# The modulation sums of the first mixer made by VectorE in half groups instead of GpSimd

## The diff under test

For the eight groups closed in the first mixer, VectorE makes the sums: for each half of a group it reads the four loaded chunks with a multiply-add per chunk (`mod_half_group`), alternating between two accumulators, and GpSimd only issues the next loads. The 16 halves stand at ten places of VectorE's order. TensorE closes the groups behind units 4 to 9 and twice behind unit 2 of the output projection. VectorE's `gate_finish` of the first mixer moves behind the second group norm. From the ninth of these groups on, GpSimd makes the sums as before.

```diff
@@ -89,7 +90,9 @@
     FIRST_PE = [1, 4]
     FIRST_ORDER = [1, 0, 2, 3, 4, 5]
 
-    MIX_SUMS = [1, 3, 4, 5, 7, 8]
+
+    MIX_DVE = 8
+    MIX_SUMS = [4, 5, 6, 7, 8, 9]
 
     with ExitStack() as ctx:
         def sem(name):
...
@@ -167,6 +170,7 @@
         ti = place("ti", [P, 2, T])
         tt = place("tt", [P, 2, T])
         ta = place("ta", [P, 2, T])
+        mod_acc2 = place("mod_acc2", [P, MC])
 
         ysq = at("ysq", [P, J, T], F32, gates_at)
         head_x = at("head_x", [P, J, TT, 2, HD], F32, gates_at + 4 * J * T)
...
@@ -278,6 +282,7 @@
         mod_first_in = [sem(f"mod_first_in{g}") for g in range(FIRST)]
         mod_step = sem("mod_step")
         mod_part = sem("mod_part")
+        mod_half = sem("mod_half")
         mod_mm = sem("mod_mm")
         mods_ready = sem("mods_ready")
         aa_ready = sem("aa_ready")
...
@@ -511,11 +516,12 @@
 
                 q = n - FIRST
                 steps = [0]
+                own = q - MIX_DVE
 
                 def step(ins):
                     steps[0] += 1
                     ins.then_inc(mod_part, 1)
-                    pool.wait_ge(mod_part, q * 7 + steps[0])
+                    pool.wait_ge(mod_part, own * 7 + steps[0])
 
                 for h in range(2):
                     part = mod_buf[:, h]
...
@@ -574,8 +580,12 @@
             for h in range(2):
                 mod_load(0, FIRST, h)
             gate_loads(0)
-            mod_groups(0, FIRST, MG)
-            mod_groups(1, 0, FIRST)
+            for q in range(MIX_DVE):
+
+                m, g = divmod(FIRST + q + 1, MG)
+                for h in range(2):
+                    pool.wait_ge(mod_half, 2 * q + h + 1)
+                    mod_load(m, g, h)
 
             pool.wait_ge(lo_done, U_UP + 1)
             mod_groups(1, FIRST, MG)
...
@@ -1081,6 +1091,28 @@
                                                              in1=acc, op0=ALU.mult, op1=ALU.add)
                     ins.then_inc(mod_step, 1)
 
+            def mod_half_group(s):
+
+                q, h = divmod(s, 2)
+                acc = (mod_acc, mod_acc2)[q % 2]
+                if h == 0:
+
+                    dve.wait_ge(mod_mm, FIRST + q)
+                else:
+                    dve.wait_ge(mod_half, s)
+                dve.wait_ge(mod_loaded[h], q * 16 + 16)
+                for k in range(KH):
+                    scalar = silu_c[:, KH * h + k:KH * h + k + 1]
+                    if h == 0 and k == 0:
+                        ins = nc.vector.tensor_scalar(acc[:], mod_buf[:, h, k], scalar, None, ALU.mult)
+                    else:
+                        ins = nc.vector.scalar_tensor_tensor(out=acc[:], in0=mod_buf[:, h, k], scalar=scalar, in1=acc[:],
+                                                             op0=ALU.mult, op1=ALU.add)
+                    if k < KH - 1:
+                        link(ins)
+                    else:
+                        ins.then_inc(mod_half, 1)
+
             def mod_finish(m):
 
                 dve.wait_ge(mod_mm, (FIRST, FIRST + 8, 4 * MG, 4 * MG)[m] + 1)
...
@@ -1266,6 +1298,13 @@
                     nc.vector.tensor_tensor(y_lo[:, J * half + j], y[:, j], y_hi[:, J * half + j].bitcast(F32),
                                             ALU.subtract).then_inc(yl_done, 1)
 
+                halves = iter(range(2 * MIX_DVE if l == 0 else 0))
+
+                def mod_halves(n):
+                    for s in itertools.islice(halves, n):
+                        mod_half_group(s)
+
+                mod_halves(1)
                 conv_lru(0)
                 split(u0 + 2)
                 conv_lru(1)
...
@@ -1275,21 +1314,28 @@
                 to_v(0)
                 scans(0)
                 split(u0 + 4)
+                mod_halves(2)
                 to_v(1)
                 scans(1)
+                mod_halves(2)
                 split(u0 + 5)
                 conv_sc(0)
+                mod_halves(1)
                 conv_sc(1)
                 split(u0 + 6)
                 conv_sc(2)
+                mod_halves(2)
                 split(u0 + 7)
                 conv_sc(3)
                 y_lru(0)
+                mod_halves(1)
                 y_lru(1)
                 split(u0 + 8)
                 y_lru(2)
+                mod_halves(2)
                 split(u0 + 9)
                 y_lru(3)
+                mod_halves(1)
                 head_factors(0)
                 split(u0 + 10)
                 group_norm(xc, 0, 0)
...
@@ -1304,8 +1350,9 @@
                 split(u0 + 11)
                 y_sc(2)
                 y_sc(3)
-                gate_finish(2 * l)
+                mod_halves(2)
                 head_factors(1)
+                mod_halves(2)
                 group_norm(bsc, 1, 0)
                 group_norm(bsc, 1, 1)
                 group_lo(bsc, 1, 0)
...
@@ -1314,6 +1361,7 @@
                 group_norm(bsc, 1, 3)
                 group_lo(bsc, 1, 2)
                 group_lo(bsc, 1, 3)
+                gate_finish(2 * l)
                 for u in range(WOUT_U):
                     for i in range(2):
                         n = 2 * u + i
...
@@ -1609,9 +1657,18 @@
                 nc.tensor.matmul(ps, hi, x_lo, start=False, stop=False)
                 return nc.tensor.matmul(ps, lo, x_hi, start=False, stop=stop)
 
+            def mix_sum(q):
+
+                pe.wait_ge(mod_half, 2 * q + 2)
+                n = FIRST + q
+                for b in range(MC // P):
+                    last = nc.tensor.matmul(banks[:, MODS_BANK, n * 3 + b:n * 3 + b + 1],
+                                            (mod_acc, mod_acc2)[q % 2][:, b * P:(b + 1) * P], ones[:], start=True, stop=True)
+                last.then_inc(mod_mm, 1)
+
             def mod_sum(n):
 
-                pe.wait_ge(mod_part, (n - FIRST) * 7 + 7)
+                pe.wait_ge(mod_part, (n - FIRST - MIX_DVE) * 7 + 7)
                 for b in range(MC // P):
                     last = nc.tensor.matmul(banks[:, MODS_BANK, bass.ds(n * 3 + b, 1)], mod_acc[:, b * P:(b + 1) * P],
                                             ones[:], start=True, stop=True)
...
@@ -1747,10 +1804,10 @@
                         gates(0)
                     if u == 2:
                         gates(1)
+                    if l == 0 and u in MIX_SUMS:
+                        mix_sum(MIX_SUMS.index(u))
                     if u == 8:
                         group_spread(0, range(3))
-                    if l == 0 and u in MIX_SUMS:
-                        mod_sum(FIRST + MIX_SUMS.index(u))
 
 
                 pe.wait_ge(lo_done, w0 + 1)
...
@@ -1771,15 +1828,14 @@
                         block_of_unit(w0, i, i, y_hi, y_lo, [k])
                 for i in range(2):
                     block_of_unit(w0 + 1, i, 2 + i, y_hi, y_lo, range(J, K))
-                if l == 0:
-                    mod_sum(FIRST + 6)
                 for u in range(2, WOUT_U):
                     pe.wait_ge(lo_done, w0 + u + 1)
                     for i in range(2):
                         pe.wait_ge(res_read, 2 * K * l + 2 * (u - 2) + i + 1)
                         block_of_unit(w0 + u, i, 2 * (u % 2) + i, y_hi, y_lo)
                     if l == 0 and u == 2:
-                        mod_sum(FIRST + 7)
+                        mix_sum(6)
+                        mix_sum(7)
 
             def up(n, s, banks_at, first):
 
```

More of the change, by code:

```diff
@@ L1 @@
+import itertools
 from contextlib import ExitStack
```

## The computation

```python
def adaln(c, w_mod, b_mod):
    m = jax.nn.silu(c) @ w_mod + b_mod
    shift, scale, gate = jnp.split(m, 3, axis=-1)
    return shift[:, None, :], scale[:, None, :], gate[:, None, :]
...
    for l in range(DEPTH):
        shift, scale, gate = adaln(c, mix_mod_w[l], mix_mod_b[l])
        h = rms_norm(x, mix_norm[l]) * (1.0 + scale) + shift
        y = hybrid_mixer(h, w_in[l], ...)
        x = x + gate * y
        shift, scale, gate = adaln(c, ffn_mod_w[l], ffn_mod_b[l])
        h = rms_norm(x, ffn_norm[l]) * (1.0 + scale) + shift
        ...
        x = x + gate * f
    return rms_norm(x, final_norm)
...
def hybrid_mixer(h, w_in, ...):
    u = h @ w_in
    x_lru, g_lru, b_sc, c_sc, x_sc = jnp.split(...)
    xc = causal_depthwise_conv(x_lru, lru_conv_w) + lru_conv_b
    y_lru = jax.nn.gelu(g_lru) * rg_lru(xc, ...)
    y_sc = b_sc * causal_depthwise_conv(c_sc * x_sc, sc_conv_w)
    y = jnp.concatenate([group_rms_norm(y_lru, gn_lru, LRU_HEADS),
                         group_rms_norm(y_sc, gn_sc, SC_GROUPS)], axis=-1)
    return y @ w_out
```

## The kernel as it stood

| | |
|---|---|
| median of three runs | 1502.3 us (1501.21 to 1503.27) |
| the profiled execution | 1507.56 us, its span 1506.0 us |
| PE busy | 1357.7 us (90%) |
| DVE busy | 894.3 us (59%) |
| ACT busy | 659.9 us (44%) |
| POOL busy | 503.2 us (33%) |
| loads of the modulation weights after the mixer's own (mod_buf<-in_ffn_mod_w) | 32 of 768.0 KB, median 5.2 us from issue to landing |

### One profiled run, no edit

How to read it: one execution, slowest core, us unless ns; L and a number is a source line. 1 busy time by engine, 2 the same in 40 slices (tenths; PEclk the granted TensorE clock), 3 DMA queues, 4 the chain that set the end, 5 groups by cost and what they waited for, 6 DMA issues and landing times.

```text
span 1506.0 us, 18951 instructions
## 1 busy us (share of the span) xinstructions
PE 1357.7 (90%) x7023; PEld 1170.7 (78%) x7024; DVE 894.3 (59%) x815; ACT 659.9 (44%) x649; POOL 503.2 (33%) x347
## 2 busy tenths in 40 slices
PE   6699789599999999898999987989999999999990
PEld 6577668488888878776688887968989898988970
DVE  3788475745344344437654544658676757778585
ACT  3344222332232222124823244557665656666563
POOL 1736882537888748892000003000000000000005
PEclk9999899799999999999999968999999999999995
DMA  9524442337778835562222047579877777999864
GB/s 336 177 81 144 153 155 77 119 102 217 246 237 270 246 117 179 160 183 86 84 84 84 1 168 266 186 242 335 275 259 264 250 252 259 345 324 336 271 207 168
DMA packets 219262, 299.08 MB, mean 199 GB/s; under 512 B 5644, under 2 KB 177924, under 8 KB 219220
## 3 DMA queue, kind: packets, MB, share of 16 engines
q1 hardware_dynamic: 198768, 222.31, 45.1%
q0 software_dynamic: 20032, 76.07, 15.5%
q10 hardware_dynamic: 420, 0.13, 0.0%
HBM read 271.22 MB, written 27.26 MB: 198 GB/s over the span
## 4 chain that ended last, share of the span: by engine, by line
PE 53%; POOL 24%; issue 12%; DVE 5%; ACT 2%; DMA 2%; POOLq 1%; ACTq 1%; DVEq 0%
PE banks L1913 10%; PE banks L1608 10%; PE banks L1609 9%; PE banks L1610 9%; POOL mod_buf L524 9%; POOL mod_buf L525 8%; PE banks L1915 4%; POOL mod_buf L530 2%; POOL mod_acc L528 2%; POOL mod_acc L531 2%; PE banks L1936 2%; PE banks L1937 2%; PE banks L1635 1%; PE banks L1853 1%; DVE h_lo L1128 1%
## 5 line engine op out<-in xcount | busy, mean ns | idle before, releaser
L1372 DVE TENSOR_TENSOR e_lo<-e_raw,e_hi 128x3072 fp32r<-128x3072 f32 (+1 forms) x99 | 306.1, 3096 | 95.4 <-ACT e_hi L906 95.4
L1608 PE MATMUL banks<-h_hi,w_hi 128*128 128x512 f32 x672 | 272.2, 405 | 23.0 <-DVE h_lo L1128 13.5
L1064 DVE TENSOR_TENSOR w_lo<-raw,w_hi 128x2048 fp32r<-128x2048 f32 (+1 forms) x66 | 193.0, 2924 | 140.3 <-ACT w_hi L667 139.2
L1609 PE MATMUL banks<-h_lo,w_hi 128*128 128x512 f32 x672 | 267.7, 398 | 0.0
L1610 PE MATMUL banks<-h_hi,w_lo 128*128 128x512 f32 x672 | 266.8, 397 | 0.0
L906 ACT ACTIVATE e_hi<-e_raw 128x3072 fp32r<-128x3072 f32 (+1 forms) x99 | 251.8, 2558 | 17.4 <-PE banks L1937 14.9
L1913 PE MATMUL banks<-ht,e_hi 128*128 128x320 f32 x880 | 228.8, 348 | 9.1 <-ACT e_silu L928 7.7
L1915 PE MATMUL banks<-ht,e_lo 128*128 128x160 f32 x880 | 208.6, 237 | 0.0
L667 ACT ACTIVATE w_hi<-raw 128x2048 fp32r<-128x2048 f32 (+1 forms) x66 | 117.4, 1779 | 200.7 <-PE banks L1610 181.6
L1913 PEld LDWEIGHTS banks<-ht,e_hi 128*128 128x128 f32 x880 | 166.7, 189 | 10.0 <-ACT e_silu L928 7.9
L1608 PEld LDWEIGHTS banks<-h_hi,w_hi 128*128 128x128 f32 x672 | 129.7, 193 | 54.2 <-DVE w_lo L1064 10.0
(11 more groups left out here) (268 smaller groups left out, 2293.4 us busy)
## 6 DMA issues: line engine op xcount, KB each, us to landing
e_raw<-in_exp_w SPq DMA_DIRECT2D x68, 1536.0 KB, 7.0
mod_buf<-in_ffn_mod_w POOLq DMA_DIRECT2D x32, 768.0 KB, 5.2
raw<-in_dense_w SPq DMA_DIRECT2D x44, 512.0 KB, 5.3
raw<-in_w_in SPq DMA_DIRECT2D x20, 1024.0 KB, 5.3
e_raw<-in_exp_w SPq DMA_DIRECT2D x16, 1280.0 KB, 5.9
e_raw<-in_exp_w SPq DMA_DIRECT2D x16, 1024.0 KB, 7.1
mod_buf<-in_mix_mod_w POOLq DMA_DIRECT2D x20, 768.0 KB, 7.8
raw<-in_dense_w SPq DMA_DIRECT2D x16, 704.0 KB, 4.6
```

What stands on the lines that cost most here:

```text
L1064: nc.vector.tensor_tensor(w_lo[:, s, 0:n], raw[:, s, 0:n], w_hi[:, s % 2, 0:n].bitcast(F32), ALU.subtract).then_inc(lo_done, 1)
L1372: nc.vector.tensor_tensor(e_lo[:, j % RAWS, 0:E_SIZE[j]], e_raw[:, j % RAWS, 0:E_SIZE[j]], e_hi[:, j % HIS, 0:E_SIZE[j]].bitcast(F32), ALU ...
L1608: nc.tensor.matmul(ps, hi, x_hi, start=start, stop=False)
L1609: nc.tensor.matmul(ps, hi, x_lo, start=False, stop=False)
```

## Timing with the edit

The kernel now needs 1.6% less time.

The changed kernel takes 1478.87 us (median of four runs, 1478.08 to 1480.48) against 1502.78 us: a ratio of 0.9842, 95% interval 0.9825 to 0.9859, or 23.9 us less.

What follows compares the result with a forecast made beforehand. The second mixer, with GpSimd silent, bounded the gain at 38.5 us; less 6 (closings), 5 (unit 5), 2 (squares), 6 (last halves) and 3 (clock), 16.5 us saved: 1486 us, range 1477 to 1496 us.

Steps and rivals of the forecast that it cites:

- The second mixer, where GpSimd is silent, is the measure: First h_lo to last residual add: first mixer 221.0 us, second 182.5 us, so GpSimd costs 38.5 us.
- 6 us of it stay: First mixer: TensorE keeps eight closing products, three matmuls of 0.25 us each, 6 us of the 38.5 us.
- VectorE's 39 us of added sums: First mixer: 16 halves of about 2.4 us, 39 us in all, mostly fit where VectorE waits for ScalarE or TensorE.
- A stop of about 5 us at unit 5: Third group's first half waits for the closing behind unit 4, unit 5's split behind it: TensorE stands about 5 us.
- 2 us for the squares of the first group norm: Halves ahead of the last gate product push the group norm's squares: about 2 us.
- 6 us for the last two halves and their late loads: Ahead of the second group norm: loads need 5.2 us to land, about 6 us more before TensorE gets y_lo.
- 3 us for a lower clock after the stops: TensorE in the first mixer: 3 us added for a lower clock after its stops.
- GpSimd's next group starts behind the same split: Stages after the first mixer: they keep their pace, as GpSimd's next group starts behind the same split as before.
- The way to slower: First mixer: all 39 us of halves delay splits TensorE waits for, plus stops: 1509 us; slower by over 0.2%: 0.04.

## Afterwards

### Why the time fell, and where the forecast was right and wrong

The kernel became faster by 23.9 us, from 1502.8 to 1478.9 us. Forecast were 1486 us, 16.5 us less, in a range of 1477 to 1496 us. The time lies inside, with the gain underrated by 7.4 us.

**The cause has two parts.** The first is that GpSimd's arithmetic shuts VectorE out. While GpSimd multiplied and added in SBUF, VectorE's operations with their inputs in SBUF were held, often to the very end of its instruction. With GpSimd's start moved behind the norm's last h_lo in the kernel before, an operation of eight columns took 3.44 us instead of 0.17 and ended with GpSimd's. In the first norm this lies on TensorE's path. From the finished modulation to the first convolution the kernel before took 28.6 us, the changed one 19.1 us, and TensorE waited 12.8 us of it before, 5.5 us after. Giving GpSimd arithmetic there in the changed kernel that nobody waits for (and a little beside a later y_lo) made it 27.4 us and the kernel 1486.1 us, 7.2 us slower by the ratios. Holding GpSimd back there in the kernel before, with three closings moved as well, made it 17.9 us.

The second part lies in the mixer behind it, 194.9 us before and 181.3 us after, and it is a matter of when GpSimd works. TensorE was made to close a group of sums behind unit 5, 7.7 us ahead of GpSimd; and GpSimd's next arithmetic fell on the first y_lo (7.52 us for three instead of 1.89, and 3.42 us for the fourth instead of 0.69), for which TensorE waited 6.7 us. Closing three groups one unit later, with every sum left on GpSimd, removed both waits: the mixer took 181.8 us and the kernel 1489.3 us, 11.5 us less. So in the mixer it was not needed that VectorE take over the sums. By the waits in the two profiles, 6.2 us of the 13.1 us are for sums and 6.7 us for the y_lo; no run removed one of the two alone, so what each is worth by itself stays open.

**Point by point.**

- *The second mixer, where GpSimd is silent, is the measure: 38.5 us between the first h_lo and the last residual add.* Right as a bound. The stretch (from the first h_lo to the last residual add of the first mixer) fell from 221.0 to 251.37 - 52.75 = 198.6 us, by 22.4 us, and still lies 16.1 us above the second mixer's 182.5 us. But the forecast booked the difference as one price of GpSimd's presence. The runs split it into stretching in the norm and waits in the mixer that hang on the moment.
- *6 us of it stay, for TensorE's eight closing products of three matmuls of 0.25 us.* A little too much: the matmuls overlap. A closing holds TensorE for 0.59 us (141.77 to 142.36 in the rows below), the eight 4.9 us in all.
- *VectorE's 39 us of added sums fit into its gaps.* Right. A multiply-add took 0.62 us, and from the first convolution on the mixer is as long (181.3 us) as with the sums on GpSimd and three closings one unit later (181.8 us). VectorE's busy time even fell by 9.4 us: the shorter old operations paid for the new ones.
- *A stop of about 5 us at unit 5, as the third group's first half waits for the first closing with the split behind it.* Right: VectorE idled 8.4 us, TensorE 4.7 us. With the split moved ahead TensorE waited 2.1 us one unit later instead, and the kernel took 1476.7 us, which its interval does not tell from the changed kernel's.
- *2 us for the squares of the first group norm.* Wrong: TensorE has no such wait in the trace of the changed kernel. The squares were there when it reached the place.
- *6 us for the last two halves and their late loads ahead of the second group norm.* This is the step that failed, and it makes up most of the 7.4 us. The halves did hold VectorE up: it idled 0.8 and 0.3 us for the two loads, not 6, and y_lo was begun 14.6 us behind the last product, 3.6 us later than in the second mixer of the kernel before. But TensorE hardly waited: when it came to the matmuls that need y_lo, at 216.25 us, y_lo was just there (216.19). The forecast added a delay of VectorE to the end without asking what slack there was. VectorE had some of its own: in the second mixer of the kernel before it stands idle for 5.4 us at this place, for TensorE's spreads. And TensorE still had three dozen matmuls and the spreads to do, a third of the matmuls slowly. The row of that idle time, and busy times and granted clock of TensorE in the changed kernel, from 200 us in stretches of 5 us (stretch, length, PE, PEld, DVE, ACT and POOL busy with instructions, PEclk, DMA share, GB/s):

```profile
836.01 1.41 DVE L1260 SCALAR_TENSOR_TENSOR bsc<-bsc,par,banks 128x512 f32<-128x512 f32 x2 [5.41 <-PE banks L1717]
```

```profile
200.00:205.00 5.00, 4.44 (x24) 3.97 (x24) 4.42 (x9) 1.55 (x3) 0.75 (x1) 0.72 0.00 0
205.00:210.00 5.00, 5.00 (x15) 3.94 (x14) 4.07 (x9) 0.00 (x0) 0.75 (x1) 0.60 0.83 256
210.00:215.00 5.00, 5.00 (x29) 4.27 (x28) 4.57 (x8) 0.17 (x1) 1.31 (x2) 1.00 0.52 147
```

Behind a short wait and two rows of 16 small sums the clock was granted at 0.60 on average from 205 us on, that is mostly its lower level of 1.2 GHz. Only 15 matmuls fit into these 5 us, where 22 would at the higher level (0.23 us from one start to the next).

- *3 us for a lower clock after the stops.* Right in size. Behind the one stop that came, at unit 5, fourteen matmuls took 6.1 us (127.95 to 134.02) instead of 3.2. The rows of TensorE in the changed kernel, with a closing further on:

```profile
127.95 0.80 PE L1656 MATMUL banks<-h_hi,w_hi 128*128 128x512 f32 x1 [4.68 <-DVE w_lo L1074]
...
134.02 0.40 PE L1658 MATMUL banks<-h_hi,w_lo 128*128 128x512 f32 x1
...
141.77 0.72 PE L1665 MATMUL banks<-ones,mod_acc 128*128 128x1 f32 x6
142.36 0.48 PE L1656 MATMUL banks<-h_hi,w_hi 128*128 128x512 f32 x1
```

- *Left out of the sum: the norm.* From the first h_lo to the first convolution the changed kernel takes 69.33 - 52.75 = 16.6 us, the second mixer of the kernel before 13.3 us. The first norm has one more split, the decay factors and the first half ahead of the convolution. With these 3.3 us, 4.9 for the closings, 4.7 for the stop and 2.9 for the lower clock behind it, 15.8 of the 16.1 us that are left have a place; the forecast had left 22.
- *GpSimd's next group starts behind the same split, so the stages after it keep their pace.* Right: from the last residual add of the first mixer to the end the profiles have 1506.0 - 277.5 = 1228.5 us before and 1477.2 - 250.6 = 1226.6 us after.
- *The way to slower: all 39 us of sums ahead of splits that TensorE waits for, and the stops, 1509 us.* It did not come about. (The 1509 us are 1502.3 - 38.5 + 6 + 39 and leave out the 5 us of the stop they name.) A time as long, 1510.8 us, came only when GpSimd was given arithmetic all over the mixer beside VectorE's sums, and by another way: stretched operations and late loads.

### What to carry to other kernels

Before work is moved off GpSimd, look at the two things it does to the others separately: which of VectorE's operations on the critical path overlap its instructions (compare the same operation where GpSimd is silent), and which engine waits for its results. The second can be had by moving the point of use, here one list of six numbers for 11.5 us. Against the first, GpSimd has to be silent at the right moment, and a shifted start moves the collision: starting behind the norm's h_lo made the kernel 8 us slower, as the arithmetic fell on a chain of tiny operations, and starting behind that chain, with the closings later, gave the norm its 9.4 us but lost 5.7 us in the mixer (1485.5 us in all). And when a delay of a feeding engine is to be priced, count first what slack it has and what the fed engine still has in hand.

### What was not expected of the hardware

A VectorE instruction of eight columns was held for 3.44 us beside GpSimd, twenty times its own length, and longer than GpSimd's multiply of 2.77 us with which it ended. A chain of tiny operations suffered most: 26 of them took 20.7 us instead of 5.1. Some of those held have one input only (a TENSOR_SCALAR took 1.70 us). VectorE's operations with one input in PSUM kept their length beside GpSimd (the residual adds 0.75 us each in both kernels). It seems to go both ways: GpSimd's add of 128x768 took between 1.80 and 3.79 us before. The one beside the split of unit 5 began at 134.20 us and took 3.78 us, 2.0 more than the shortest, while that split ran until 136.28.
